# A two-block model on one core: the last expert pair joined by one-hot products on TensorE, and the two program paths ended inside the last experts

## The diff under test

1. **The last pair stays in SBUF.** `YD` loses pair 7. For pair 7, DVE first multiplies the one-hot tile by the combination weights (`W7A`, `W7B`), PE turns these (two banks `("onehot", i)`, 8 transposes put ahead of `("tr", 7, i)`), and ACT copies them to `T7A` (= `combT`) and `T7B` (= `g2r[:, 0:512]`, twice 64 rows) ahead of its copies to `fHT`. ACT instead of DVE copies the three banks of down products of pair 7. PE's `joined(a)` multiplies `T7A`, `T7B` with `fYA[1]`, `fYB[1]`; DVE's `from_bank` adds the banks to `XT`. The gather of the other pairs starts once pair 6 is in `YD`; rows of pair 7 are out of bounds there, keep what the buffer held, and have weight 0 (`wr1`, `wr2`).
2. **Buffers move.** `G1` is slot 2 of the ring, `G2` lies in `fYA[0]` and `XE`. SP's load "2u" (into slot 2) waits for `s_x2` = 4. `JQ` and `JS` move too, and DVE's wait on the "b4" transposes goes.
3. **PE's order at the seam** is written out in `pe_few`: four of the eight "b4" tiles come after `joined(1)`, the other four after the last `v_part`. The idle products go.
4. **The paths end later.** The mixer of block 2, the choice and experts 0 to 3 of block 2 are now in both paths (`rest`, `HERE = 4`); the paths meet ahead of expert 4.
5. **Zeroing.** POOL sets both `XQ` buffers to zero at the start of `pool_few`.

```diff
+            for i in range(2 if p == 7 else 0):
+                few_tile(("onehot", i), f_t7, 2 * i + 1)
@@ pe_few, in the loop over p @@
                 if p + 1 < 8:
                     gate_a(p + 1)
+                else:
+                    b = pe_few_bank(("onehot", 0))
+                    PE.wait_ge(f_pb, w7 + 1)
+                    transposes(b, [W7A[:, a, :] for a in range(4)]).then_inc(f_g7, 1)
+                    b = pe_few_bank(("onehot", 1))
+                    for a in range(4):
+                        x = PE.transpose(b[0:64, sl(a, P)], W7B[:, a, :], ident)
+                    x.then_inc(f_g7, 1)
...
+            def joined(a):
+                for h in range(2):
+                    PE.matmul(bank[C7[a][h]][:, :], T7A[:, sl(a, P)], fYA[1][:, sl(h)], start=True, stop=False, skip_group_check=True)
+                for h in range(2):
+                    r = slice(64 * h, 64 * h + 64)
+                    PE.matmul(bank[C7[a][h]][:, :], T7B[r, sl(a, P)], fYB[1][r, :], start=False, stop=True,
+                              tile_position=(64 * h, 0), skip_group_check=True).then_inc(f_xt, 1)
...
+            PE.wait_ge(f_t7, 3)
+            joined(0)
+            joined(1)
+            pe_b_rows(0, 4)
+            PE.wait_ge(f_xd, x7 + 4)
+            pe_turn_scaled(0)
+            PE.wait_ge(k_b4c, 4)
+            joined(2)
+            pe_v_part(0, 0, 6)
+            pe_turn_scaled(1)
+            pe_v_part(0, 6, KT)
+            PE.wait_ge(s_jv, V_R1(1) + 1)
+            PE.wait_ge(s_ja, A_SQ(1) + 3)
+            joined(3)
+            pe_v_part(1, 0, 6)
+            PE.wait_ge(f_xd, x7 + 6)
+            pe_turn_scaled(2)
@@ act_few, in the loop over p @@
+                if p == 7:
+                    AC.wait_ge(f_g7, 1)
+                    AC.wait_ge(k_bs, 1)
+                    AC.activation(T7A, bank[f_bank["onehot", 0]][:, :], ACT.Copy).then_inc(f_t7, 1)
+                    AC.wait_ge(f_g7, 2)
+                    for h in range(2):
+                        AC.activation(T7B[64 * h:64 * h + 64, :], bank[f_bank["onehot", 1]][0:64, :], ACT.Copy).then_inc(f_t7, 1)
                 for i in range(2):
                     AC.wait_ge(f_tr, 2 * p + i + 1)
...
+            AC.activation(jd, eps, ACT.Sqrt).then_inc(a_ch, ach())
+            AC.wait_ge(s_yd[1], 48 * 3)
+            for i in range(3):
+                AC.wait_ge(*((f_d0, 8), (fj_d, 15), (fj_d, 16))[i])
+                AC.activation(fYB[1] if i == 2 else fYA[1][:, sl(i)], bank[f_bank["d", 7, i]][:, :], ACT.Copy).then_inc(f_y7, 1)
+            act_join()
@@ dve_few @@
+            def from_bank(a, h):
+                x = XT[:, a * D + h * T:a * D + h * T + T]
+                DV.wait_ge(f_xt, c7 + 2 * a + h + 1)
+                DV.wait_ge(f_y1, 2 * a + 2)
+                return DV.tensor_tensor(x, x, bank[((6, 7), (4, 5), (2, 3), (0, 1))[a][h]][:, :], ALU.add).then_inc(f_xd, 1)
...
+            gathered(0)
+            gathered(1)
             dve_join(first, second)
@@ pool_few @@
+            PO.wait_ge(s_o, 8)
+            for i in range(2):
+                PO.memset(XQ[i], 0.0).then_inc(s_po, po())
+            PO.wait_ge(s_po, po.n)
...
+        HERE = 4
         with nc.If(most_v <= FEW):
             pe_few()
...
+            rest()
...
         with nc.Else():
             pe_many()
...
+            rest()
...
+        pe_last(HERE, 16)
+        act_last(HERE, 16)
```

More of the change, by code:

```diff
@@ L1621, in dve_few @@
                     mul(p + 1)
-                for i in range(3):
+                for i in range(3 if p < 7 else 0):
                     DV.wait_ge(*((f_d0, p + 1), (fj_d, 2 * p + 1), (fj_d, 2 * p + 2))[i])
@@ L1681, in sp_few @@
             SP.wait_ge(s_xg[0], 32)
[L1682 removed]
+            sp_experts((s_x2,))
         area = Area(mark)
@@ L1789, in pe_many @@
             PE.wait_ge(m_x, 8 * 16)
+            PE.wait_ge(k_bs, 1)
+            PE.wait_ge(s_5a, A_BT + 1)
+            pe_b_rows(0, 4)
+            pe_turn_scaled(0)
+            for a in range(4):
+                pe_v_part(a, 0, 6)
+                if a < 3:
+                    pe_turn_scaled(a + 1)
+                pe_v_part(a, 6, KT)
         def act_many():
@@ L1932, in v_tiles @@
                 tile(("V", g, i), k_mm, g + 1)
-        for i in range(8):
+        for i in range(4):
             tile(("b4", i), k_b4c, i + 1)
@@ L1942, in build @@
                 tile(("v", a), a_vn, a + 1)
+        for i in range(4, 8):
+            tile(("b4", i), k_b4c, i + 1)
         t_bank["s", 0], t_bank["s", 1] = 7, 6
@@ L2092, in build @@
         a_ch, ach = sem("act_chain"), Count()
-        def pe_mixer2():
[L2095 to L2129, removed]
@@ new lines, in pe_b_rows, with pe_turn_scaled @@
+        def pe_b_rows(n0, n1):
+            for n in range(n0, n1):
+                g, i = divmod(n, 2)
+                transposes(pe_bank(("b4", n)), [BS[i][:, 4 * g + j, :, :] for j in range(4)]).then_inc(k_bt, 1)
+        def pe_turn_scaled(a):
+            PE.wait_ge(s_jv, V_T(a) + 2)
+            for h in range(2):
+                b = pe_bank(("t", a, h))
+                for k in range(4):
+                    o = a * D + (4 * h + k) * P
+                    x = PE.matmul(b[:, sl(k, P)], XT[:, o:o + P], DG[a % 2], start=True, stop=True)
+                x.then_inc(j_tr, 1)
@@ new lines, in pe_v_part @@
+        def pe_v_part(a, k0, k1):
+            wv, s, n = weights("2v", 8)
+            b = pe_bank(("v", a)) if k0 == 0 and a > 1 else bank[t_bank["v", a]]
+            if k0 == 0:
+                PE.wait_ge(s, n)
+                PE.wait_ge(s_jv, V_R1(a) + 1)
+                PE.wait_ge(s_ja, A_SQ(a) + 3)
+            for k in range(k0, k1):
+                x = PE.matmul(b[:, :], H2[:, k * T + a * P:k * T + a * P + P], wv[:, k, :], start=k == 0, stop=k == KT - 1)
+            if k1 == KT:
+                x.then_inc(b_v, 1)
@@ L2236, in pe_mixer2, with act_b_turned @@
                                                            for k in range(KT)]).then_inc(s_rp, 1)
-        def act_mixer2():
-            for i in range(8):
+        def act_b_turned(n0, n1):
+            for i in range(n0, n1):
                 AC.wait_ge(k_bt, k_b4 + i + 1)
@@ L2569, in combine @@
                               tile_position=(64 * h, 0)).then_inc(e_co, 1)
[L2571 to L2574, removed]
+            if n0 == 0:
+                PE.wait_ge(d_sel, 1)
+                for h in range(2):
+                    picks(2 * h, 2 * h + 2, P_BANK[h])
+            for n in range(n0, n1):
                 s0 = n % 2 * 64
@@ L2623, in pe_choice @@
                         picks(4 * c - 4, 4 * c, HB[c - 1])
-            for a in range(4):
-                combine(15, a)
+            if n1 == 16:
+                for a in range(4):
+                    combine(15, a)
         def act_choice():
@@ L2630, in act_choice, with act_last @@
             AC.activation(idle_, eps, ACT.Silu)
-            for n in range(16):
+        def act_last(n0, n1):
+            for n in range(n0, n1):
                 if n == 2:
@@ L2732, in combine @@
                     DV.tensor_tensor(y, y, co_bank(i)[:, :], ALU.add).then_inc(d_co, 1)
[L2734 to L2738, removed]
+            if n0 == 0:
+                sel(0)
+                DV.wait_ge(s_pn, 32)
+                for q in range(4):
+                    gained(2 * q, 2 * q + 2, P_BANK[q], q + 1)
+            for n in range(n0, n1):
                 gates(n)
@@ L2758, in dve_choice, with dve_end @@
                         DV.tensor_tensor(XK[:, sl(a, D)], XK[:, sl(a, D)], YS[:, sl(a, D)], ALU.add).then_inc(d_y, 1)
+            if n1 == 16:
+                for a in range(4):
+                    combine(15, a)
+        def dve_end():
             def inverse(a):
@@ L2780, in sp_choice, with sp_last @@
             SP.wait_ge(s_cp, P2_LG)
-            for n in range(n_ec + 10, len(loads)):
+            for n in range(n_ec + 10, n_ec + 12 * HERE):
+                sp_load(n)
+        def sp_last():
+            for n in range(n_ec + 12 * HERE, len(loads)):
                 sp_load(n)
@@ L2800, in build, with rest @@
         most_v = nc.values_load(most[0:1, 0:1].bitcast(U32), min_val=0, max_val=T)
-        n_dv = dv.n
+        n_dv, n_ch = dv.n, ach.n
+        def rest():
+            pe_mixer2()
+            act_mixer2()
+            dve_mixer2()
+            pool_mixer2()
+            sp_mixer2()
+            pe_choice()
+            pe_last(0, HERE)
+            act_choice()
+            act_last(0, HERE)
+            dve_choice()
+            dve_last(0, HERE)
+            sp_choice()
+        HERE = 4
         with nc.If(most_v <= FEW):
```

121 lines of the change are left out of this document (81 added, 40 removed).

## Baseline

| | |
|---|---|
| median of 3 runs | 1958.92 us (1956.61 to 1964.52) |
| the profiled execution, by itself | 1971.48 us |
| its span in the trace | 1970.1 us |
| PE busy in the span | 1860.6 us (94%) |
| DVE, ACT, POOL busy | 669.7, 259.3, 54.2 us |
| HBM read | 574.35 MB |
| granted PE clock, mean | 0.981 of full |

### One profiled run, no edit

The page is one execution under the profiler, slowest core; times in us unless marked ns, Lnnn a source line. Parts: engine busy times, 40 slices in busy tenths (PEclk is TensorE's granted clock), DMA queues, the critical chain, the costliest instruction groups (busy, mean ns, idle before and its releaser), DMA issues.

```text
span 1970.1 us, 21611 instructions
## 1 busy us (share of the span) xinstructions
PE 1860.6 (94%) x9328; PEld 919.3 (47%) x9328; DVE 669.7 (34%) x1251; ACT 259.3 (13%) x473; POOL 54.2 (3%) x63
## 2 busy tenths in 40 slices
PE   8999999989999989999999999999999998898986
PEld 4778786543353354577554343434333242332422
DVE  7885453351122347964222111111111111111123
ACT  1251000210000055031020000000000000000001
POOL 0000000032110010000000000000000000000000
PEclk9999999989999999999989999999999999999998
DMA  7512226268999922123547999999999999999996
GB/s 225 152 43 81 90 86 243 88 217 355 422 424 417 351 103 87 42 70 128 215 195 330 408 422 428 427 427 427 427 428 427 428 427 428 426 429 427 428 427 258
DMA packets 86819, 584.40 MB, mean 297 GB/s; under 512 B 25592, under 2 KB 27016, under 8 KB 55488
## 3 DMA queue, kind: packets, MB, share of 16 engines
q1 hardware_dynamic: 79744, 562.72, 69.9%
q10 hardware_dynamic: 3584, 11.65, 1.5%
q0 software_dynamic: 3392, 8.61, 1.3%
HBM read 574.35 MB, written 10.49 MB: 297 GB/s over the span
## 4 chain that ended last, share of the span: by engine, by line
PE 79%; DMA 12%; DVE 5%; issue 2%; ACT 1%; SPq 0%; DVEq 0%; POOL 0%; ACTq 0%
PE ps L251 26%; PE ps L2588 15%; PE ps L1401 12%; PE ps L2612 11%; DMA AR<-in_w_up 6%; DMA ring<-in_w_up 5%; PE ps L2224 3%; PE ps L828 3%; PE ps L2568 2%; PE ps L265 2%; PE ps L2119 1%; PE ps L742 1%; DVE AR L2745 0%; DMA AR<-in_xT 0%; DVE AR L2732 0%
## 5 line engine op out<-in xcount | busy, mean ns | idle before, releaser
L2588 PE MATMUL ps<-AR 128*64 128x512 f32 x1200 | 269.6, 596 | 14.5 <-DMA AR<-in_w_up 11.2
L251 PE MATMUL ps<-AR,ring 128*128 128x256 f32 (+1 forms) x904 | 277.0, 459 | 2.5 <-DVE AR L2409 2.3
L1401 PE MATMUL ps<-ring,AR 128*32 128x512 f32 x1536 | 253.1, 597 | 3.5 <-ACT AR L1547 2.2
L2732 DVE TENSOR_TENSOR AR<-AR,ps 128x512 f32<-128x512 f32 x104 | 66.8, 684 | 458.2 <-PE ps L2568 458.2
L251 PEld LDWEIGHTS ps<-AR,ring 128*128 128x128 f32 x904 | 171.7, 191 | 97.7 <-issue 78.5
L2588 PE MATMUL ps<-ring,AR 128*64 128x512 f32 x848 | 191.2, 596 | 12.4 <-DMA ring<-in_w_up 11.5
L2588 PEld LDWEIGHTS ps<-AR 128*64 128x64 f32 x1200 | 82.6, 137 | 194.3 <-issue 159.3
L251 PE MATMUL ps<-AR 128*128 128x256 f32 (+6 forms) x600 | 123.7, 353 | 8.0 <-DVE AR L1228 3.5
L1401 PE MATMUL ps<-AR 128*32 128x512 f32 x768 | 128.3, 600 | 1.0 <-issue 1.0
L1401 PEld LDWEIGHTS ps<-ring,AR 128*32 128x32 f32 x1536 | 79.0, 111 | 104.2 <-issue 101.9
L2612 PE MATMUL ps<-ring,AR 128*64 128x512 f32 x512 | 123.8, 630 | 1.4 <-ACT AR L2644 1.3
(11 more groups left out here) (389 smaller groups left out, 1588.8 us busy)
## 6 DMA issues: line engine op xcount, KB each, us to landing
AR<-in_w_up SPq DMA_DIRECT2D x38, 2048.0 KB, 33.8
AR<-in_w_gate SPq DMA_DIRECT2D x37, 2048.0 KB, 35.0
AR<-in_w_down SPq DMA_DIRECT2D x32, 2048.0 KB, 32.4
ring<-in_w_down SPq DMA_DIRECT2D x32, 2048.0 KB, 34.0
ring<-in_w_gate SPq DMA_DIRECT2D x27, 2048.0 KB, 37.6
ring<-in_w_up SPq DMA_DIRECT2D x26, 2048.0 KB, 35.8
ring<-in_exp_w_gate SPq DMA_DIRECT2D x15, 2048.0 KB, 9.7
ring<-in_w_in SPq DMA_DIRECT2D x14, 2048.0 KB, 9.1
```

The lines of the kernel that those rows point to most:

```text
L251: x = PE.matmul(ps, l, r, start=i == 0, stop=i == len(pairs) - 1)
L1401: yield k, c, PE.matmul(b[32 * c:32 * c + 32, :], rows(k), w(k), start=k == 0, stop=k == nk - 1, tile_position=(0, 32 * c), skip_group_che ...
L2588: x = PE.matmul(GU[2 * m + f // 2][64 * (f % 2):64 * (f % 2) + 64, :], XS[:, k, s0:s0 + 64], w[:, kk_, f * 512:(f + 1) * 512], start=k == ...
L2732: DV.tensor_tensor(y, y, co_bank(i)[:, :], ALU.add).then_inc(d_co, 1)
```

## On the chip

Change in run time: +0.15%.

The changed kernel takes **1963.22 us** (median of 16 runs, 1960.56 to 1965.63); the kernel before takes 1960.59 us beside it (16 runs, 1956.61 to 1964.72). The ratio is **1.0015, 95% interval 1.0008 to 1.0022**, or +2.9 us (1.6 to 4.3). The forecast was +2.2 us and "the same".

The account below looks back on a forecast made before the run. PE sets the time up to the last experts, then the weight stream, so only the path to near 1050 us counts. Terms 4.06 - 2.5 + 0.7 = +2.2 us take the median from 1958.92 to 1961.1 us; range 1954 to 1969.

Parts of the forecast that it names:

- The hold by `k_bs`: Pair 7's down products start and end 4.06 us late, as ACT's one-hot copies must first wait for `dve_b_powers((3,))`.
- From t to the end of v: From the end of pair 7's down products (t) to the end of the v products: 51.1 against 53.6 us, -2.5 us.
- the way to `turn(0)`: At the seam, `turn(0)` was to start 8.8 us behind the end of pair 7's down products.
- Zeroing (+0.7): POOL's two fills of the gather buffers send the first gather out 0.7 us late, adding 0.7 us.
- the rows show no slack: PE's first transposes at 412.21 follow the idle products without a gap, so the first gather's delay counts: 0.7 us.
- The way out (0): Leaving the program path, about 4.4 us on PE, moves to between experts 3 and 4, where it costs 0.
- The forecast gap of 4 to 8 us: Sign to look for: PE stands 4 to 8 us ahead of expert 4 with the DMA share still 1.0.
- no hold: Rival: ACT's one-hot copies hold nothing ahead of pair 7's down products; 1957.0 us, chance 0.16.
- PE starves under the gathers: Rival: PE lacks instructions while gathers meet loads under pair 7's down products and `joined`; full price 5.8 us, 1966.9, chance 0.12.
- the way out took 2.5 us and not 20: Rival: leaving the path under full DMA engines takes over 20 us, so the stream gaps; +10 us or more, chance 0.04.
- the loss at 446 goes: Rival: PE's 5.8 us loss in the first pairs goes because zeroing moves the gathers; 1955.3 us, chance 0.05.

Follow-up runs that it names:

- the version with before's own pairs: The kernel before with only the later meeting of the two program paths, ahead of expert 4, without one-hot join and zeroing: 1962.04 us, ratio 1.0009.

## Looking back

### Why the prediction was right, and where it was not

**The hold by `k_bs` (+4.06): right, +4.38.** PE's start moved from 1.23 us ahead of the end of `k_bs` to 2.93 us behind it, 4.16 us; the rest is clock. Moving the copies alone gives back 5.1 us of time. The prediction saw that before's first groups already ran slow, 1.08 us in place of some 0.6, but took it as given: it followed a wait of 2.24 us, while in the version with before's own pairs a wait of 2.06 us left the clock up, and from `k_bs` to t it is 9.11 us there. Between those two the hold is worth 4.4 to 6.2 us.

**From t to the end of v (-2.5): right in kind, too large; -1.2 in the trace.** The term mis-sized is the way to `turn(0)`, t+9.8 where I had t+8.8. Three of its parts are too short. `joined(0)` starts at t+1.23 and not at t+0.7: behind ACT's last copy PE needs another 0.56 us, of which the new order of the waits saves 0.46. The step is 2.95 us long (690.09 - 687.14), not 2.83. From its end to the gained row (691.62) it is 1.5 us, not 1.2. From the gained row to `turn(0)` it is 4.1 us, as forecast, and from there to the s products 42.4 us where the forecast had 42.3. PE's work in the four `joined` is on the path nearly in full, as the version without the 64-row products shows, and added products ahead of s count in full.

**Zeroing (+0.7): wrong, 0.** The step that failed is "the rows show no slack". It looked at PE's rows, but POOL has slack: the indices come 2.44 us after it could start, and the two fills need 2.72; they end 0.24 us behind the indices, and the gather follows them faster than it followed the indices. The working was also too high on its way: a fill took 1.39 us on average, where the slope from narrow rows gave 1.8, and two of 1.8 us from 402.4 end 0.5 us behind 405.58, not 0.7. The Trainium skill (GPSIMD Engine Reference, "Elementwise — side-by-side cycle accounting") leads to an estimate of 1.3 us for a fill. The trace agrees with that. The Trainium skill (GPSIMD Engine Reference, "Key points") says that the engine shares its SBUF interfaces with VectorE. The record of DVE's cast agrees as far as it goes: it grows from 0.17 to 1.37 us beside the fill, but L1651 ends 2.44 us after the cast's start in both traces, so nothing was late.

**The way out (0): right.** In before it stood in the hole of the gather, 4.2 us. Now PE pays 2.46 us and 1.6 us of lower clock (granted 0.50 from 1261.3 to 1264.5) at expert 4, and the stream takes it, as it takes most of the added idle products. PE's first wait for a load in before ended at 1447.71 and not at 1457, so it had about half a us less in hand than I had worked out, which changes nothing. The Trainium skill (Runtime: NRT & Kernel Launch, "Instruction fetch mechanics") says that a taken branch to a target outside the fetched window waits until a DMA has fetched it. The gap stands at expert 4 in the versions whose paths meet there (2.46 us, and 2.95 us with before's own join) and not in the one that meets at the seam, which agrees; that this one shows no gap at the seam either is not explained by it. The forecast gap of 4 to 8 us was too long. Why the same way out costs PE nothing behind the v products is open: the quiet DMA engines and the 8.75 us of work ahead of it both speak for it, and no run tells them apart. Neither is enough alone: in before the way out took 4.2 us with the DMA engines at a share of 0.31 (692.3 to 696.6 us) and PE idle, and at expert 4 PE has work right up to the gap, with the DMA engines full.

**The sum.** 4.4 - 1.2 + 0 + 0 = +3.2 us, measured +2.9 (1.6 to 4.3); with the hold at 6.2 it would be +5.0, outside. The rest of the distance to the forecast time of 1961.1 us is its base: 1958.92 us, from three runs, is 1960.59 in sixteen. The forecast +2.2 was nearer than its terms, and that was luck: the way from t was 1.3 us too good, the hold 0.3 us too good and the zeroing 0.7 us too bad. Of the rivals, "no hold" fell with ACT's order; "PE starves under the gathers" did not happen (no "issue" gap in pair 7's products); the way out took 2.5 us and not 20; "the loss at 446 goes" is seen in the traces, but as that of a single execution of before.

### What to carry over

When a copy is put into an engine's queue for a later user, look at what it waits for and at who stands behind it: here three copies that nobody needed before t held two that PE was waiting for, and putting them behind turned a loss of 2.9 us into a gain of about 2.2. Filling a hole pays only by its length less the work that is put into it and less the work that had been hidden in it. A cost that can't be avoided goes where another resource sets the time; adding the same idle work at both places shows where that is.

### What was not expected of the hardware

- The granted clock falls to the 1.2 GHz level after PE's idle stretches of 5.57 us and 6.81 us (and after the 2.46 us at expert 4), and the products behind take up to 1.8 times as long (3.78 against 2.07 us); moving the idle products away from the end of the wait cost some 3.5 us in this way. After 1.00 and 2.06 us of idle time it stayed up, after 2.24 us in before it did not (granted 0.51 from 679.3 to 682.7); these are single executions, and no rule is read from them.
- Waits that are already satisfied cost PE some 0.1 us each on average: moving the four behind the one that is late (three banks and `f_t7`) ahead of it saved 0.46 us (1.26 against 0.80).
- A cast of 8 columns on DVE that starts 0.04 us behind the first fill on POOL shows 1.37 us, about the length of that fill (1.39 us), and 0.17 without it, with no delay for what follows.
